# Delta stage of an eight-core encoder step: the turned block inverse begun by a ScalarE copy and ended by a VectorE add

## The edit

At level 0 the transpose of `X_1` still comes from products with the identity on TensorE; the copy of `X_1` to the other partitions, formerly also products with the identity, is now two ScalarE copies from SBUF to SBUF. At the last level the products with the identity that turned `X` are gone; VectorE adds the old `X_T` from the other partitions to the last increment in PSUM, in two operations of 64 partitions in place of a copy and an add of 128. The counts of the semaphores follow.

```diff
             def first_inverse(n):
                 pe.wait_ge(s["X_1_ready"], n + 1)
-                def turned(c, i):
-                    r = rows_of[c]
-                    return r, X_1[r, n % 2, i, :], K["ident"][r, r]
-                def moved(c, i):
-                    r = rows_of[c]
-                    return crossed[c], K["ident"][r, r], X_1[r, n % 2, i, :]
-                two_banks((n, 0), turned, moved)
+                bank_free("X_ready0", X_count, (n, 0))
+                for i in range(H):
+                    for c in range(2):
+                        r = rows_of[c]
+                        last = pe.matmul(ps_X[r, 0, i * C:(i + 1) * C], X_1[r, n % 2, i, :], K["ident"][r, r],
+                                         start=True, stop=True)
+                last.then_inc(s["Z_done0"], 1)
...
             def add_to_inverse(n, l):
-                pe.wait_ge(s["X_ready1"], X_count[n, l - 1])
+                if l == 1:
+                    pe.wait_ge(s["X_T_begun"], n + 1)
+                else:
+                    pe.wait_ge(s["X_ready1"], XT_count[n, l - 1])
...
-                def left_turned(c, i):
-                    r = rows_of[c]
-                    return r, X[r, b, i, :], K["ident"][r, r]
-                def right_turned(c, i):
-                    r = crossed[c]
-                    return rows_of[c], Y[r, b, i, :], X_T[r, b, i, :]
                 if l < last_level(n):
                     two_banks((n, l), inverse, inverse_turned)
                 else:
-                    two_banks((n, l), left_turned, right_turned)
+                    bank_free("X_ready1", XT_count, (n, l))
+                    for i in range(H):
+                        for c in range(2):
+                            r = crossed[c]
+                            last = pe.matmul(ps_X[rows_of[c], 1, i * C:(i + 1) * C], Y[r, b, i, :], X_T[r, b, i, :],
+                                             start=True, stop=True)
+                    last.then_inc(s["Z_done1"], 1)
...
+            def turned_begun(n):
+                act.wait_ge(s["X_1_ready"], n + 1)
+                if n >= 2:
+                    act.wait_ge(s["X_ready1"], XT_count[n - 2, last_level(n - 2)])
+                for c in range(2):
+                    last = act.activation(rows(X_T[crossed[c], n % 2]), rows(X_1[rows_of[c], n % 2]), ACT.Identity)
+                last.then_inc(s["X_T_begun"], 1)
...
                 if has(k, 3):
                     product_copied(k, 3)
+                if exists(k + 1):
+                    turned_begun(k + 1)
                 if preparing:
                     rows_rounded(k + 2)
...
             def inverse_begun(n):
                 dve.wait_ge(s["Z_done0"], X_count[n, 0])
                 dve.tensor_copy(rows(X[:, n % 2]), ps_X[:, 0, 0:W]).then_inc(s["X_ready0"], 1)
-                dve.wait_ge(s["Z_done1"], X_count[n, 0])
-                dve.tensor_copy(rows(X_T[:, n % 2]), ps_X[:, 1, 0:W]).then_inc(s["X_ready1"], 1)
...
                 else:
-                    dve.tensor_copy(rows(XT[:]), ps_X[:, 0, 0:W]).then_inc(s["X_ready0"], 1)
-                    dve.wait_ge(s["Z_done1"], X_count[n, l])
-                    dve.drain()
-                    dve.tensor_tensor(rows(XT[:]), rows(XT[:]), ps_X[:, 1, 0:W], ALU.add).then_inc(s["X_ready1"], 1)
+                    for c in range(2):
+                        last = dve.tensor_tensor(rows(XT[rows_of[c]]), x_T[crossed[c]], ps_X[rows_of[c], 1, 0:W], ALU.add)
+                    last.then_inc(s["X_ready1"], 1)
```

More of the change, by code:

```diff
@@ L1600, in stage_delta @@
                              "fac_ready sums_ready row_high_ready rows_split diag_ready kv_done kv_ready G_done wgt_ready qk_done mats_ready L_ready X_1_ready "
-                             "Z_done0 Z_done1 X_ready0 X_ready1 Y_done Y_ready wT_done wT_ready v_done v_ready faded_ready "
+                             "X_T_begun Z_done0 Z_done1 X_ready0 X_ready1 Y_done Y_ready wT_done wT_ready v_done v_ready faded_ready "
                              "state_done state_ready out_done out_added sq_ready out_ss_ready "
@@ L1640, in stage_delta @@
         X_order = [(k + a, l) for k in ROUNDS for a, l in ((1, 0),) + turns if has(k + a, l)]
-        Y_count, X_count = ({e: i + 1 for i, e in enumerate(order)} for order in (Y_order, X_order))
+        natural_order = [(n, l) for n, l in X_order if l < last_level(n)]
+        turned_order = [(n, l) for n, l in X_order if l > 0]
+        Y_count, X_count, XT_count = ({e: i + 1 for i, e in enumerate(order)} for order in (Y_order, natural_order, turned_order))
         crossed = [rows_of[1 - c] for c in range(2)]
@@ L1791, in first_masks @@
                 if n >= 2:
-                    pool.wait_ge(s["X_ready1"], X_count[n - 2, 0])
+                    pool.wait_ge(s["X_ready0"], X_count[n - 2, 0])
+                    pool.wait_ge(s["X_T_begun"], n - 1)
                 pool.tensor_tensor(X_1[:, n % 2], L[:, n % 2, 0], ident[:].unsqueeze(1).to_broadcast([P, H, C]), ALU.add
@@ L1916, in two_banks @@
                 bank_free("X_ready0", X_count, event)
-                bank_free("X_ready1", X_count, event)
+                bank_free("X_ready1", XT_count, event)
                 for i in range(H):
@@ L1973, in add_to_inverse @@
                 else:
-                    two_banks((n, l), left_turned, right_turned)
+                    bank_free("X_ready1", XT_count, (n, l))
[5 more added lines that the diff above has]
+                    last.then_inc(s["Z_done1"], 1)
             def solved(n):
-                pe.wait_ge(s["X_ready1"], X_count[n, last_level(n)])
+                pe.wait_ge(s["X_ready1"], XT_count[n, last_level(n)])
                 pe.wait_ge(s["kv_ready"], n + 1)
@@ L2348, in inverse_begun @@
                 dve.tensor_copy(rows(X[:, n % 2]), ps_X[:, 0, 0:W]).then_inc(s["X_ready0"], 1)
-                dve.wait_ge(s["Z_done1"], X_count[n, 0])
-                dve.tensor_copy(rows(X_T[:, n % 2]), ps_X[:, 1, 0:W]).then_inc(s["X_ready1"], 1)
             def inverse_updated(n, l):
                 x, x_T = rows(X[:, n % 2]), rows(X_T[:, n % 2])
-                dve.wait_ge(s["Z_done0"], X_count[n, l])
                 if l < last_level(n):
+                    dve.wait_ge(s["Z_done0"], X_count[n, l])
                     dve.tensor_tensor(x, x, ps_X[:, 0, 0:W], ALU.add).then_inc(s["X_ready0"], 1)
-                    dve.wait_ge(s["Z_done1"], X_count[n, l])
+                dve.wait_ge(s["Z_done1"], XT_count[n, l])
+                if l < last_level(n):
                     dve.tensor_tensor(x_T, x_T, ps_X[:, 1, 0:W], ALU.add).then_inc(s["X_ready1"], 1)
                 else:
-                    dve.tensor_copy(rows(XT[:]), ps_X[:, 0, 0:W]).then_inc(s["X_ready0"], 1)
-                    dve.wait_ge(s["Z_done1"], X_count[n, l])
-                    dve.drain()
-                    dve.tensor_tensor(rows(XT[:]), rows(XT[:]), ps_X[:, 1, 0:W], ALU.add).then_inc(s["X_ready1"], 1)
+                    for c in range(2):
+                        last = dve.tensor_tensor(rows(XT[rows_of[c]]), x_T[crossed[c]], ps_X[rows_of[c], 1, 0:W], ALU.add)
+                    last.then_inc(s["X_ready1"], 1)
             def state_updated(n, c):
```

## The computation

```python
kb = k * beta
lower = jnp.where(strict, jnp.einsum("...id,...jd->...ij", kb, k) * decay, 0.0)
rhs = jnp.concatenate([v * beta, kb * jnp.exp(gc)[..., None]], -1)
sol = lax.linalg.triangular_solve(lower + jnp.eye(chunk, dtype=F32), rhs,
                                  left_side=True, lower=True, unit_diagonal=True)
u, w = sol[..., :dv], sol[..., dv:]
...
def step(s, inp):
    v_new = u_i - jnp.einsum("bhck,bhkv->bhcv", w_i, s)
    o = q_i * exp(gc_i) @ s + a_i @ v_new
    s = s * exp(g_last) + (k_i * exp(g_last - gc_i)).T @ v_new
```

## The kernel as it stood

| | |
|---|---|
| time, median of 3 runs | 1184.84 us (1179.23 to 1185.62) |
| the profiled execution's own time | 1179.36 us |
| its span on the slowest core (core 3) | 1177.5 us |
| span of the other cores | 1166.8 to 1176.7 us |
| busy share: TensorE, its weight loads, VectorE, ScalarE, GpSimd | 87%, 76%, 58%, 41%, 23% |
| first and last matmul of `ps_d_inverse` | 465.2 us and 796.3 us |

### Profiler output for the unedited kernel

The page is one execution under the profiler, slowest core; times in us unless marked ns, Lnnn a source line. Parts: engine busy times, 40 slices in busy tenths (PEclk is TensorE's granted clock), DMA queues, the critical chain, the costliest instruction groups (busy, mean ns, idle before and its releaser), DMA issues. The chain is left out here.

```text
span 1177.5 us, 34649 instructions; the slowest of 8 cores (1166.8 to 1177.5 us)
## 1 busy us (share of the span) xinstructions
PE 1021.5 (87%) x14654; PEld 892.6 (76%) x14654; DVE 681.8 (58%) x1422; ACT 483.2 (41%) x1098; POOL 276.2 (23%) x507
## 2 busy tenths in 40 slices
PE   3689999998999456899989899986798999999995
PEld 1467878778999335888888887773467789999994
DVE  2477584864824453565666657544775567777343
ACT  0346263562324131244444434333355455555332
POOL 0010110110010253555464646412310040000000
PEclk9789999999999785699999999997798989999998
DMA  8777977744463212011111120003902435555532
GB/s 261 214 227 218 249 228 234 189 148 134 119 176 111 52 17 59 3 31 47 37 41 40 36 56 19 22 17 102 269 16 75 124 95 174 165 176 164 164 105 41
DMA packets 72633, 136.99 MB, mean 116 GB/s; under 512 B 12288, under 2 KB 41792, under 8 KB 72480
## 3 DMA queue, kind: packets, MB, share of 16 engines
q1 hardware_dynamic: 69152, 123.83, 37.2%
q10 hardware_dynamic: 2336, 8.46, 2.6%
q0 software_dynamic: 992, 2.50, 0.6%
HBM read 120.92 MB, written 13.95 MB: 115 GB/s over the span
## 5 line engine op out<-in xcount | busy, mean ns | idle before, releaser
L423 PE MATMUL ps_feature<-hT_high,w_in_high 128*128 128x512 f32 (+2 forms) x440 | 151.8, 345 | 5.1 <-DVE hT_low L635 4.2
L424 PE MATMUL ps_feature<-hT_low,w_in_high 128*128 128x512 f32 (+2 forms) x440 | 149.4, 339 | 0.0
L425 PE MATMUL ps_feature<-hT_high,w_in_low 128*128 128x512 f32 (+2 forms) x440 | 148.5, 338 | 0.0
L2716 DVE TENSOR_TENSOR own_w_low<-const_ring,own_w_high 128x1024 fp32r<-128x1024 f32 x74 | 90.9, 1230 | 71.3 <-ACT own_w_high L2640 71.3
L2560 PE MATMUL ps_own<-own_in_high,own_w_high 128*128 128x290 f32 (+1 forms) x416 | 126.2, 303 | 3.5 <-DVE own_in_low L2772 3.3
L1784 POOL TENSOR_TENSOR d_minus_L<-d_matrices,delta_level_T 128x384 f32<-128x384 f32 x100 | 98.0, 1001 | 116.4 <-DVE d_matrices L2343 116.4
L2561 PE MATMUL ps_own<-own_in_low,own_w_high 128*128 128x290 f32 (+1 forms) x416 | 123.7, 297 | 0.0
L2562 PE MATMUL ps_own<-own_in_high,own_w_low 128*128 128x290 f32 (+1 forms) x416 | 123.1, 296 | 0.0
L2640 ACT ACTIVATE own_w_high<-const_ring 128x1024 fp32r<-128x1024 f32 x74 | 78.3, 1059 | 92.8 <-PE ps_own L2562 52.6
L504 ACT ACTIVATE w_in_high<-w_in_ring 128x1024 fp32r<-128x1024 f32 (+2 forms) x57 | 56.3, 997 | 99.4 <-DMA w_in_ring<-in_w_in 52.7
L423 PEld LDWEIGHTS ps_feature<-hT_high,w_in_high 128*128 128x128 f32 x440 | 84.0, 191 | 15.4 <-issue 6.1
(11 more groups left out here) (398 smaller groups left out, 2479.2 us busy)
## 6 DMA issues: line engine op xcount, KB each, us to landing
const_ring<-in_w_ada SPq DMA_DIRECT2D x48, 512.0 KB, 8.7
w_in_ring<-in_w_in SPq DMA_DIRECT2D x45, 512.0 KB, 7.1
const_ring<-in_w_gate SPq DMA_DIRECT2D x22, 512.0 KB, 3.6
const_ring<-in_w_up SPq DMA_DIRECT2D x22, 512.0 KB, 3.6
const_ring<-in_w_down SPq DMA_DIRECT2D x22, 512.0 KB, 3.7
x_tile<-in_x_prompt ACTq DMA_DIRECT2D x16, 512.0 KB, 5.7
scratch_convT<-conv_sum SPq DMA_DIRECT2D x18, 256.0 KB, 3.4
d_convT<-scratch_convT SPq DMA_DIRECT2D x33, 128.0 KB, 2.3
```

The source lines that it names most:

```text
L423: pe.matmul(out, high[:, cols], h_high, start=(k == 0), stop=False)
L424: pe.matmul(out, high[:, cols], h_low, start=False, stop=False)
L425: last = pe.matmul(out, low[:, cols], h_high, start=False, stop=(k == DC - 1))
L2716: dve.tensor_tensor(w_low[:, u % SPLIT], w[:, u % RAW], w_high[:, u % SPLIT].bitcast(F32), ALU.subtract).then_inc(s["low_ready"], 1)
```

## Forecast, written ahead of the run

The prediction took TensorE to set the pace in the delta stage, busy 72.78 of 80 us. 17 tiles x 0.2 us (0.1 products, 0.1 logs) made 3 us, so 1184.8 became about 1182 us, 8 in 10 between 1173 and 1189.

## On the chip

The kernel now needs 0.96% less time.

The kernel after takes 1168.69 us (median of 5 runs, 1167.85 to 1170.38) beside 1180.28 us of the kernel before in the same runs: a ratio of 0.9904, 95% interval 0.9879 to 0.9929, so 11.3 us faster.

A forecast was written before the change was run, and what follows sets the result against it.

The forecast's parts named there:

- The identity products hold almost no TensorE time, since the second bank runs beside the first: Delta stage, TensorE: a tile's 24 identity products held almost no time; one bank takes 0.97 us, the second fills idle quadrants.
- So taking them away is worth 0.1 us per tile: Delta stage, TensorE: removing one bank leaves the length as is; 0.05 us allowed at each of two places per tile.
- The ScalarE copies fall into idle time: Two added ScalarE copies, 0.97 us per tile, fall in its 2.9 us wait for the factor logs; priced at nothing.
- The logs come 0.5 us sooner, of which 0.1 us per tile count: VectorE loses a 0.548 us copy ahead of the factor logs; most of the gain ends as waiting for TensorE.
- TensorE waits for GpSimd's first inverse, which comes no sooner: Delta stage: GpSimd's first inverse, for which TensorE waited 1.5 us in four tiles, comes no sooner.
- The sum of 3 us: Whole forecast gain: 17 tiles x 0.2 us, taken from 1184.8 us.
- The alternative that the forecast named, 34 us if the products ran one after the other: Delta stage, TensorE: two banks of 1.0 us in 17 tiles give 34 us, 1151 us; held for unlikely.

## Review

### Why the prediction was wrong

**The main cause.** TensorE's instructions no longer come too late. Before the change TensorE stood still for 9.0 us on a core (mean of eight) in gaps at the ends of blocks of 256 instructions, and after it for 1.1 us. The change takes 97 instructions out of the 1110 of a round. With all the removed products put back and read by nobody, and everything else as in the new kernel but for the semaphore waits that these products need, the gaps came back (10.6 us), and the 16 rounds of the stage took 298.0 us in place of 287.9, as in the kernel before (298.4). At full granted clock a round went from 18.59 to 18.08 us. From start to start of TensorE's instructions, block ends took 0.82 us less of it and the short intervals elsewhere 0.28 us less, the wait for the copied wT 0.41 us more and that for the first inverse 0.16 us more.

**The second half, which only counts with the first.** The products left out alone, with VectorE's copy kept, bring 0.39 us of these 0.51 us a round, and 5.8 us of the 10.5 us in the 16 rounds; the whole kernel then takes 0.9979 of before, 2.5 us less. VectorE's and ScalarE's part alone, with the products kept, brings nothing at full clock (18.76 us a round) and 0.4 us in the 16 rounds. While TensorE waits for instructions, the copied wT is there in time (0.2 to 1.5 us of waits). Without those waits TensorE runs into it (7.7 us), and then it pays that the factor logs come 0.24 us sooner (4.1 us). With a VectorE operation put into the copy's place in the new kernel, 839 ns where the copy took 548, the wait for wT rose to 10.0 us, the round at full clock to 18.59 us, and the whole to 1.001 of before.

**Step by step.**

- *The identity products hold almost no TensorE time, since the second bank runs beside the first*: right in the main. From the first to the last start of the level 0 group the kernel before has 0.66 us and the one after 0.64 us. Over a whole round the short intervals between starts shrank by 0.28 us, where the forecast allowed 0.1 us and the products one after the other would have held 2 us. The page of the Trainium skill "TensorEngine Tiling (Array Packing)", section Key Properties, says that different tiles of the array can load weights and multiply in parallel; the trace agrees, with 0.66 us for two banks and 0.64 us for one.
- *So taking them away is worth 0.1 us per tile*: this is the step that failed. The forecast priced a product by the time that it holds the array and not by the instructions that have to be brought, and the gaps at block ends shrank by 7.9 us on a core, some 0.5 us a tile. One 64x64 product is four of them, two weight loads and two matmuls. The row for the products L X showed 1.9 us of idle time put down to "issue" in 80 us; the forecast printed that row and did not ask what it was. By the waits there were 10.2 us of it between 520 and 760 us.
- *The ScalarE copies fall into idle time*: right. They took 1.05 us a tile, and ScalarE's wait for the factor logs shrank from 11.5 to 6.2 us in four tiles.
- *The logs come 0.5 us sooner, of which 0.1 us per tile count*: the logs came 0.24 us sooner, since the first small VectorE operation behind the dropped copy now starts while a GpSimd operation of 128x384 runs, and took 454 ns in place of 162; a round without block gaps got 0.2 us shorter. The mechanism was right, and what it is worth was mis-sized: with the block gaps in place it is worth nothing, and without them it counts nearly in full.
- *TensorE waits for GpSimd's first inverse, which comes no sooner*: right, and that wait grew from 9.7 to 10.9 us, which took 1.2 us of the gain back.
- The sum of 3 us and the range down to 1173 us missed the measured 1168.69 us. The alternative that the forecast named, 34 us if the products ran one after the other, is ruled out by the 0.66 and 0.64 us, and by the kernel with all products back, which took 1.004 of before.

**On the supply.** The Trainium skill's page "Runtime: NRT & Kernel Launch", section Instruction fetch mechanics, says that instructions are refilled in blocks of 16 KiB, 256 instructions, by the sequencer's own DMA queue, and that crossing a block is mostly hidden. The trace agrees on the 256 and on the packets (1.80 MB in 110 for 28319 instructions). It differs on the second point: 9.0 us on a core were not hidden here, in gaps of up to 1.7 us.

**What stays open.** Why equal numbers of instructions cost differently by place: with the level 0 products alone put back the gaps had 5.3 us, and with those of the last level 0.8 us, at 1061 and 1062 instructions in a round. It is not the luck of where the blocks end in the new kernel: moved by half a block, its rounds took 287.7 us with no gaps. How much of the 10.5 us is clock is known as an estimate only: the rounds had 7.0 us less at the lower granted clock after the change, and the kernel with the last level's products back, which had 8.0 us more of it than the new kernel and the same rounds at full clock, took 2.1 us longer, so some 2 us. Nor is it known why the kernel with all products back took 1.004 of before; its rounds at full clock were 0.17 us longer.

### What to carry to other kernels

Where small matmuls run side by side in quadrants of the array, price one by its instructions too: look for idle time of TensorE put down to "issue", and count whether it recurs every 256 instructions. Products that hold next to no time can then still be worth removing, first of all where many instructions follow with no wait between them. And ask for each gain what the engine will run into next: the products left out alone brought 0.39 us a round and the dropped copy, with what came in its place, alone nothing, and together they brought 0.51 us, for the wait for instructions hid the wait for the copy. Compare stretches with the same granted clock when you add such pieces up.

### What the runs showed of the hardware

- In the rounds of the kernel before a block of 256 instructions lasted 256 x 18.6 / 1110 = 4.3 us on average, and 9 to 12 block ends of a core had a gap of over 0.25 us; after it lasted 256 x 18.1 / 1013 = 4.6 us, and none to two had one. In the kernel after one block was used up in 2.6 us with no gap behind it, on every core, when the one before had lasted 5.5 us.
- VectorE was held up by GpSimd. An addition of 128x384 with both operands in SBUF, put behind the first copy of a tile, took 792 to 851 ns in all 109 cases in which a GpSimd operation of 128x384 was running when it started, and ended 0.41 to 0.42 us behind that operation; in the other 19 it took 546 to 550 ns. The additions of the same size with one operand in PSUM took 547 ns.
- In the same way the first small VectorE operation behind the 128x384 copy took 405 to 461 ns in all 103 cases of the kernel after in which it started beside such a GpSimd operation, and ended 0.03 us behind it; in the other 25 it took 159 to 163 ns, as before the change. With the second copy dropped it starts sooner, while GpSimd still works, so that a dropped operation of 0.55 us brought only 0.24 us.
